# A hybrid decoder step on one core: rings of nine and ten gather places in place of eight and eleven

### What is the reference?

```python
def peer(xn, p):
    ...
    best, pos = lax.top_k(cand, PEER_TOPK)
    expert = jnp.take_along_axis(cand_id, pos, axis=-1)
    gate = jax.nn.softmax(best, axis=-1).astype(xn.dtype)
    ...
    def block(args):
        xk, ek, gk = args
        u = p['peer_u'][ek]
        v = p['peer_v'][ek]
        a = jax.nn.gelu(jnp.einsum('td,ted->te', xk, u))
        return jnp.einsum('te,ted->td', gk * a, v)
```

### What does the change do?

One place of the ring of `v` goes to the ring of `u`. The sum of the places, the order of the instructions on every engine, and the work and bytes of every instruction stay; the place numbers, the addresses behind them and the values that the gathers wait for follow the two constants. The first batch of `v` gathers, at slot 12, has ten in it in place of eleven, and that of `u` nine in place of eight.

```diff
-RING = 8
-VRING = 11
+RING = 9
+VRING = 10
```

### Where does the old version spend its time?

The page is one execution under the profiler, slowest core; times in us unless marked ns, Lnnn a source line. Parts: engine busy times, 40 slices in busy tenths (PEclk is TensorE's granted clock), DMA queues, the critical chain, the costliest instruction groups (busy, mean ns, idle before and its releaser), DMA issues.

```text
span 3979.5 us, 45056 instructions
## 1 busy us (share of the span) xinstructions
PE 3102.4 (78%) x13427; PEld 1618.8 (41%) x13427; DVE 2674.8 (67%) x6884; ACT 957.5 (24%) x1901; POOL 2419.0 (61%) x2196
## 2 busy tenths in 40 slices
PE   8998879868888889785888888788778886666345
PEld 5775345434434544342334444344334442433001
DVE  2327886564777666665778887888778877544653
ACT  1211221110132200201344334433343333000100
POOL 0004557665764477666666676676666666757776
PEclk9999889989997799997889998999889887766568
DMA  6557989999998799999999999999999999999998
GB/s 216 135 178 278 363 287 393 409 410 374 396 403 294 279 382 410 411 411 367 338 344 349 357 371 339 356 360 368 347 343 350 347 359 376 395 369 395 370 375 340
DMA packets 434387, 1387.36 MB, mean 349 GB/s; under 512 B 60953, under 2 KB 119290, under 8 KB 429730
## 3 DMA queue, kind: packets, MB, share of 16 engines
q0 software_dynamic: 313344, 1140.99, 75.1%
q1 hardware_dynamic: 120802, 243.49, 17.3%
HBM read 1354.17 MB, written 30.11 MB: 348 GB/s over the span
## 4 chain that ended last, share of the span: by engine, by line
PE 34%; DVE 22%; issue 13%; POOL 10%; DMA 9%; another core or an unknown queue 4%; DVEq 4%; ACT 3%; SPq 1%; ACTq 0%; POOLq 0%
POOL arena L1816 10%; DVE arena L1929 7%; PE ps L2130 6%; PE ps L1887 5%; PE ps L859 4%; DMA arena<-in_peer_u,arena 3%; DVE arena L2286 2%; DMA arena<-in_peer_v,arena 2%; DMA arena<-in_w_peer 2%; PE ps L1099 2%; PE ps L1192 2%; PE ps L809 2%; PE ps L1030 1%; PE ps L1007 1%
## 5 line engine op out<-in xcount | busy, mean ns | idle before, releaser
L1816 POOL DMA_INDIRECT arena<-in_peer_u,arena x1088 | 1210.3, 1112 | 954.4 <-DVE arena L1929 349.2
L1816 POOL DMA_INDIRECT arena<-in_peer_v,arena x1088 | 1207.1, 1109 | 582.5 <-issue 305.8
L1929 DVE CUSTOM_DVE_ANT_0 arena<-arena 128x1024 f32<-128x1024 f32 x1088 | 1314.4, 1222 | 352.1 <-DMA arena<-in_peer_u,arena 273.3
L1887 PE MATMUL ps<-arena 128*32 128x512 f32 x4352 | 671.5, 691 | 271.8 <-DMA arena<-in_peer_v,arena 208.2
L2130 PE MATMUL ps<-arena 128*128 128x512 f32 x1056 | 586.0, 682 | 59.8 <-issue 42.2
L1887 PEld LDWEIGHTS ps<-arena 128*32 128x32 f32 x4352 | 141.5, 120 | 649.9 <-issue 637.9
L2130 PEld LDWEIGHTS ps<-arena 128*128 128x128 f32 x1056 | 203.3, 214 | 245.5 <-issue 237.2
L1192 PE MATMUL ps<-arena 128*128 128x384 f32 (+2 forms) x896 | 247.4, 429 | 53.4 <-DMA arena<-in_w_peer 52.3
L2286 DVE TENSOR_REDUCE arena<-arena 128x8 f32<-128x512 f32 x264 | 180.5, 684 | 143.4 <-ACT arena L2225 81.2
L2225 ACT ACTIVATE arena<-ps 128x512 f32<-128x512 f32 x264 | 158.1, 599 | 470.6 <-PE ps L2130 328.6
L2138 PEld LDWEIGHTS ps<-arena 128*128 128x128 f32 x1056 | 177.2, 210 | 151.7 <-issue 150.2
(11 more groups left out here) (240 smaller groups left out, 3854.7 us busy)
## 6 DMA issues: line engine op xcount, KB each, us to landing
arena<-in_w_peer SPq DMA_DIRECT2D x64, 576.0 KB
arena<-in_w_merge SPq DMA_DIRECT2D x24, 1536.0 KB
arena<-in_cache SPq DMA_DIRECT2D x256, 144.0 KB
arena<-in_peer_u,arena POOLq DMA_INDIRECT x1088
arena<-in_peer_v,arena POOLq DMA_INDIRECT x1088
arena<-in_w_front SPq DMA_DIRECT2D x33, 512.0 KB
arena<-in_w_out SPq DMA_DIRECT2D x24, 512.0 KB
arena<-s_dram SPq DMA_DIRECT2D x68, 128.0 KB
```

What stands on the lines that cost most here:

```text
L1816: self.nc.gpsimd.indirect_dma_start(out=ring[:, slot, :], out_offset=None, in_=self.I[table], in_offset=bass.IndirectOffsetOnAxis(ap=self. ...
L1887: mm = self.nc.tensor.matmul(self.acc[32 * j:32 * j + 32, n, :], self.diag[:, (q0 + j) // 16 % DIAGS, (q0 + j) % 16, :], self.v_ring[:, (q ...
L1929: self.nc.vector.tensor_tensor_reduce(out=u, in0=u, in1=self.xrep[jg % self.XBUF], scale=1.0, scalar=0.0, op0=ALU.mult, op1=ALU.add, accum ...
```

### How long did it take before?

| | |
|---|---|
| time, median of 3 runs | 3968.08 us (3963.32 to 3969.39) |
| the profiled execution | 3981.32 us, span 3979.5 us |
| PE, DVE, ACT, POOL busy | 78%, 67%, 24%, 61% |
| queue of the gathers (q0) | 1140.99 MB, 75.1% of the 16 engines' span |
| DMA over the span | mean 349 GB/s |
| chain that ended last | PE 34%, DVE 22%, issue 13%, POOL 10%, DMA 9% |

### What was predicted before the run?

It took the kernel to be bound, where changed, by how far POOL can issue gathers ahead of their users. Waits changed by one eighth sum to -14 us; half, -7 us, gave 3961 us; no range was stated.

### Did it help?

Change in run time: +0.41%.

The kernel with rings of nine and ten takes 3989.42 us (median of 32 runs, 3960.17 to 4012.65), the kernel before 3971.01 us beside it (32 runs, 3938.73 to 3992.75): a ratio of 1.0041, 95% interval 1.0023 to 1.0059. It is slower by 0.4%.

The account below looks back on a forecast made before the run.

Parts of the forecast that it names:

- no work is added: Whole kernel: the change removes no work and adds none; it only lets POOL run nine slots ahead of DVE, not eight.
- the guaranteed lead over TensorE shrinks to seven slots: Second table's ring: four places are freed together, so eleven guarantee POOL a lead of eight slots over PE, ten only seven.
- The rival told beside the forecast: POOL's in-order queue: waits for second-table places stop first-table gathers, 2.8 us at half of 71 waits; about 4020 us, chance unstated.
- the lead was averaged over the four phases of a group: Both rings: lead of 7, 8, 9 and 9 against 8, 8, 8 and 8, 0.25 slots more in the mean.
- each wait was scaled by one eighth: POOL's waits for places: -349.2/8 behind DVE and +239.6/8 behind PE, in sum -14 us.
- TensorE's hunger for `v` lay in the last stage: PE's wait for second-table rows: 139.5 of 208.2 us in the last stage, where DMA data and not a place is missing.

### Why the prediction missed: two leads in one queue, and the smaller one rules both

The forecast was 3961 us, slightly faster; it came out at 3989.42 us, 0.41% above the kernel before (interval 0.23% to 0.59%).

**The main cause.** The expert part runs in 1088 slots, and in each of them GpSimd (POOL) issues one gather of each table; the lead is how far POOL is ahead of the engine that uses the rows, in slots or in the time from a gather's start to its use. The place taken from the ring of the second table (`v`) is the loss, and the place given to the first (`u`) buys nothing in this order of issue. With the `v` place taken away and given to nobody (rings of 8 and 10) the kernel was slower by 0.35% (0.14% to 0.57%), the change with its ninth `u` place by 0.41%. TensorE frees four `v` places together, so ten places guarantee POOL a lead of seven slots over TensorE, where eleven gave eight. POOL issues both tables' gathers in one order, so when the `v` gather stops, the `u` gather behind it stops too. In the trace POOL's waits behind TensorE rose from 239.6 to 477.9 us, 99 of the 113, with 473.0 of the 477.9 us, at the first place of a four, and those behind VectorE fell from 349.2 to 54.0 us. Of the `u` gathers of slots 40 to 1087, 87 of 1048 started with all other places of their ring still in use after the change, and 519 before it: the ninth place was hardly ever filled to its limit. The mean time from a gather's start to its use fell in both streams, from 20.4 to 19.3 us for `u` and from 24.5 to 23.2 us for `v`: the larger `u` ring ended with less lead.

The Trainium skill, "PSUM — Partial Sum Buffer", section "Engine vs sequencer instructions", says that GpSimd's queue is strictly first in, first out. The trace agrees: after the change the `v` gather at 798.44 us waited 7.90 us for TensorE, and the next `u` gather started only at 799.68 us, behind it.

**What was right.** That no work is added, and that the guaranteed lead over TensorE shrinks to seven slots, was right. The rival told beside the forecast, that a stop for `v` holds up the `u` gathers and starves VectorE as well, had the direction of the time, and the stop is in the trace. That the starving carries the loss is not shown: VectorE's wait for `u` rows rose from 273.3 to 296.3 us, but with the `v` place given to nobody it was 265.6 us and the kernel as slow. The price put on that rival, about 4020 us, was some 30 us too high (its own terms, half of 71 stops at 2.8 us less at most the whole gain of 44 us, even give 4024 or more).

**The step that failed.** The two rings' limits were read as if they were independent, in two steps. First, the lead was averaged over the four phases of a group (7, 8, 9, 9 against 8), which gave a gain of a quarter of a slot. But POOL is not held at an average: nearly all its wait for TensorE was at the phase with seven, and while it stops there it issues for neither table. Measured, the `u` lead did not grow but fell by 1.1 us. Second, each wait was scaled by one eighth: that behind VectorE should have fallen by 44 us and that behind TensorE risen by 30 us. They moved by 295.2 and 238.3 us. Two limits that lay at the same point, eight and eight, shared the waits between them according to who came last; when one moved by a slot, most of them passed to that one. The size of a wait row says who was last, not what a slot is worth. The sum of POOL's waits fell by 56.9 us while the kernel grew slower.

The claim that TensorE's hunger for `v` lay in the last stage, where no place is missing, did not protect the change either. Its wait for `v` rows rose from 208.2 to 242.4 us in all, and in the last stage (3500 to 3950 us) only from 139.5 to 147.7 us: most of the rise lay in the stages before.

**What bears it out.** The same trade in the other direction, rings of 7 and 12, was slower by 0.59% (0.38% to 0.81%), with the waits reversed: 556.7 us behind VectorE, 52.6 us behind TensorE. And with the change's nine and ten places, but each `v` gather issued one slot later, so that POOL asks for a `v` place when TensorE stands eight slots behind, no loss clear of the noise was left (ratio 1.0008, 0.9985 to 1.0031), VectorE's wait for `u` fell to 207.0 us and the `u` lead rose to 21.6 us. So the ninth place does give lead once the order lets it. That it also gives time is likely but not shown, as this interval overlaps that of the change.

**Which half of the harm is larger is not settled.** The blocked queue is not all: with all eleven `v` places and the `v` gathers two slots later, POOL waited for TensorE for only 41.1 us, and the kernel was still slower by 0.49% (0.25% to 0.74%), with the `v` lead down from 24.5 to 19.9 us. The late rows are not all either: with nine `v` places the same shift brought the loss from 0.85% to 0.46%, with the `u` lead up from 16.7 to 20.3 us and the `v` lead down from 20.5 to 19.5, though these two intervals overlap a little. Priced from these three runs, a microsecond of `u` lead is worth about 0.14% and one of `v` lead 0.12%, estimates both; for the change that is 1.1 x 0.14 + 1.3 x 0.12 = 0.31%, within the measured interval. The split, about half from each stream, is no firmer than the price of `u`, which rests on those two overlapping intervals. The pricing was formed after the runs, and none was made to test it.

**Open.** The move made twice, rings of 10 and 9, lost 1.50% (1.05% to 1.94%), where rings of 8 and 9 with nearly the same leads (17.1 and 20.9 us against 16.8 and 20.6) lost 0.54% and, on another chip, 0.85%. It had only 4 runs, on a chip where the kernel before took 4010.54 us, and it was not repeated on another. Its one earlier wait, at slot 9, is not the reason: its dot product of slot 40 starts at 452.5 us, against 452.3 in the kernel before. What made the rest stays open.

### What carries over to other kernels?

What follows is drawn from one kernel and 19 places. Where one engine issues two streams in a fixed order, compute for each ring the slot at which it stops the queue in its worst phase (places less the size of the group that is freed together, and one more), and look at the lower one: here a place more in the ring with the higher stop point bought nothing that could be measured. Level stop points are not enough by themselves: with nine places of `v` and its gathers two slots later both stood at eight, and the kernel was slower by 0.46%, with the rows of `v` asked for later. Don't price a ring by the rows of waits for its places: where two limits coincide, the rows only say which came last. Measure instead the time from issue to use in each stream, and expect less of either to cost.

### What did the runs show of the hardware?

The duration of a gather instruction on POOL is not that of the transfer: most took 0.94 us in the stretch shown, while the mean time from a `u` gather's start to its use was 19.3 us after the change, and VectorE still waited 296.3 us in all for such rows to land. The Trainium skill, "Perfetto Trace Analysis", section "DMA Instruction — SWDGE (GPSIMD)", says that such an instruction's recorded end is when the descriptors are made, not when the data has moved; these rows agree.

The same 1088 `u` gathers took POOL 1210.3 us before and 1233.8 us after, mean 1112 against 1134 ns, with no more bytes; the largest took 6.5 and 6.4 us. The mean lies between 1102 and 1134 ns in all eleven traces. What lengthens some of them was not tried.
